# Projecting the next head between query tiles: two slivers of twelve matmuls instead of four of six

## What was changed

The four slivers of each query tile (two of the eight k-tiles each, six matmuls) become two slivers of four k-tiles (twelve matmuls). The sliver ahead of the first transposes and the one behind `output` go; the ones behind each group of transposes double. The number of matmuls is the same. In the last head, the condition for `out_products` is written anew and its place is the same.

```diff
@@ da_phase, tensor engine, head(h, u, first, last), per query tile n
                         scores(h, u, n + 1)
                     elif not last:
                         scores(h + 1, 1 - u, 0)
-                    if not last:
-                        piece(h + 1, n, (0, 1))
-                    elif n >= 2:
+                    if last and n >= 2:
                         out_products(n - 2)
...
                     turn_p(h, n, 0)
                     if not last:
-                        piece(h + 1, n, (2, 3))
+                        piece(h + 1, n, range(4))
                     turn_p(h, n, 1)
                     if not last:
-                        piece(h + 1, n, (4, 5))
+                        piece(h + 1, n, range(4, 8))
                     output(h, u, n)
-                    if not last:
-                        piece(h + 1, n, (6, 7))
                     if n == 0 and not first:
                         square_sum(h - 1, 1)
```

## What the kernel has to compute

```python
proj = h @ w_in
q, k, v, z = jnp.split(proj, [DA_WIDTH, 2 * DA_WIDTH, 3 * DA_WIDTH], axis=-1)
...
def block(qb):
    sc = jnp.einsum('bqhcd,bkhcd->bhcqk', qb, k, preferred_element_type=f32) * scale
    p = jax.nn.softmax(sc, axis=-1)
    p = p[:, :, 0] - lam * p[:, :, 1]
    return jnp.einsum('bhqk,bkhd->bqhd', p.astype(v.dtype), v)

o = _from_blocks(lax.map(block, _to_blocks(q)))
o = _rmsnorm(o, subln_g) * (1.0 - lambda_init)
o = o.reshape(b, s, DA_WIDTH) * jax.nn.silu(z)
```

## Where the time went without the edit

| | us |
|---|---|
| time, median of 3 (2954.78 to 2957.46) | 2955.66 |
| profiled execution, its own time | 2956.77 |
| span of the profile | 2955.0 |
| PE busy (95% of the span) | 2794.8 |
| DVE busy (51%) | 1501.6 |
| ACT busy (40%) | 1184.0 |
| POOL busy (32%) | 952.4 |

### One profiled run, no edit

How to read it: one execution, slowest core, us unless ns; L and a number is a source line. 1 busy time by engine, 2 the same in 40 slices (tenths; PEclk the granted TensorE clock), 3 DMA queues, 4 the chain that set the end, 5 groups by cost and what they waited for, 6 DMA issues and landing times. The chain is left out here.

```text
span 2955.0 us, 38622 instructions
## 1 busy us (share of the span) xinstructions
PE 2794.8 (95%) x14702; PEld 2300.1 (78%) x14702; DVE 1501.6 (51%) x1956; ACT 1184.0 (40%) x1962; POOL 952.4 (32%) x490
## 2 busy tenths in 40 slices
PE   7999999999999999979799999999799989999988
PEld 6787787688888888766577778777576878888876
DVE  6765665704454244456466565566633434444443
ACT  4133222424444244524345545545623434444331
POOL 4463452164444434330433323233031440000020
PEclk9999999999999999989899999999999999999999
DMA  4223323111011111031211111111041110000021
GB/s 166 85 78 127 122 72 127 72 50 37 29 36 30 43 30 29 29 122 43 67 43 36 44 30 43 30 43 36 8 157 36 50 45 13 8 15 8 15 86 57
DMA packets 57307, 162.36 MB, mean 55 GB/s; under 512 B 8400, under 2 KB 10064, under 8 KB 57168
## 3 DMA queue, kind: packets, MB, share of 16 engines
q1 hardware_dynamic: 49968, 134.17, 14.2%
q10 hardware_dynamic: 7200, 26.22, 2.8%
HBM read 133.99 MB, written 17.99 MB: 51 GB/s over the span
## 5 line engine op out<-in xcount | busy, mean ns | idle before, releaser
L108 POOL TENSOR_SCALAR w_hi<-w_raw 128x1024 fp32r<-128x1024 f32 x126 | 138.2, 1096 | 1434.4 <-PE pj L134 478.6
L110 POOL TENSOR_TENSOR w_lo<-w_raw,w_hi 128x1024 fp32r<-128x1024 f32 x126 | 312.4, 2480 | 19.4 <-issue 7.3
L1300 PE MATMUL pj<-x_hi,w_hi 128*128 128x512 f32 x672 | 279.0, 415 | 4.0 <-POOL w_lo L110 4.0
L1302 PE MATMUL pj<-x_hi,w_lo 128*128 128x512 f32 x672 | 263.1, 392 | 0.0
L1301 PE MATMUL pj<-x_lo,w_hi 128*128 128x512 f32 x672 | 262.8, 391 | 0.0
L132 PE MATMUL pj<-x_hi,w_hi 128*128 128x512 f32 x544 | 218.6, 402 | 3.3 <-DVE gate_cumsum L576 3.0
L1748 PE MATMUL pj<-x_hi,w_hi 128*128 128x512 f32 x480 | 211.1, 440 | 8.5 <-POOL w_lo L110 8.5
L134 PE MATMUL pj<-x_hi,w_lo 128*128 128x512 f32 x544 | 212.7, 391 | 0.0
L133 PE MATMUL pj<-x_lo,w_hi 128*128 128x512 f32 x544 | 212.6, 391 | 0.0
L1993 DVE TENSOR_REDUCE da_neg_max<-at 128x1 f32<-128x1024 f32 x128 | 150.6, 1217 | 84.6 <-PE at L1776 84.4
L1750 PE MATMUL pj<-x_hi,w_lo 128*128 128x512 f32 x480 | 190.7, 397 | 0.0
(11 more groups left out here) (366 smaller groups left out, 6627.9 us busy)
## 6 DMA issues: line engine op xcount, KB each, us to landing
w_raw<-w_slots SPq DMA_DIRECT2D x158, 512.0 KB, 3.5
o_t<-ada_t ACTq DMA_DIRECT2D x24, 512.0 KB, 3.6
ada_row<-ada_t ACTq DMA_DIRECT2D x24, 512.0 KB, 3.6
x_res<-o_t SPq DMA_DIRECT2D x24, 512.0 KB, 2.8
o_t<-x_res SPq DMA_DIRECT2D x24, 512.0 KB, 6.3
da_swapped<-da_raw SPq DMA_DIRECT2D x64, 128.0 KB, 2.3
o_t<-x_t SPq DMA_DIRECT2D x4, 1024.0 KB, 9.3
o_t<-x_t SPq DMA_DIRECT2D x8, 512.0 KB, 5.6
```

Of the source, the lines that this page charges most:

```text
L110: nc.gpsimd.tensor_tensor(g.w_lo[:, u, :], g.w_raw[:, u, :], g.w_hi[:, u, :], ALU.subtract)\
L1300: nc.tensor.matmul(proj(half), g.w_hi[:, u, w], g.x_hi[:, k, cols[half]], start=(k == 0), stop=False)
L1302: mm = nc.tensor.matmul(proj(half), g.w_lo[:, u, w], g.x_hi[:, k, cols[half]], start=False, stop=(k == KT - 1))
```

## Forecast, written ahead of the run

The prediction took TensorE to bound the kernel. From 2955.7 us it took off 7 for the joints and added 2 for waits, giving about 2951 us, with 2938 to 2969 in 8 of 10 cases.

## On the chip

Slower: a run takes 0.69% more time than it did.

The changed kernel takes 2975.46 us (median of 4 runs, 2974.59 to 2979.15) against 2955.8 us of the kernel before beside it: ratio 1.0069, 95% interval 1.0056 to 1.0083. It is slower by about 20 us. One of the ten runs of a kernel further down, with four slivers in turns 3, 4 and 5, took 4021.35 us at a granted clock of 0.649, and its median and ratio leave that run out.

The account below looks back on a forecast made before the run.

Parts of the forecast that it names:

- TensorE bounds the stage: Differential attention: TensorE runs nearly without a gap, a tile takes a little over 10 us, and the matmuls stay the same.
- The joints between kinds of matmul give 5 to 9 us: Sliver entries on TensorE: about 88 ns each, two of four go in 56 tiles, at most 9.9 us; 5 to 9 counted.
- Where VectorE sat idle before the next tile's scores came (36 of 54 tiles), p is ready without the cover: First transposes: in 36 of 54 tiles VectorE idled 2.0 us on average, so losing some 1.4 us of cover adds no wait.
- The tiles that are late cost 0 to 5 us more, since GpSimd's work starts earlier and leaves more of the combine alone: The other 18 tiles: GpSimd's split and rotations start some 2 us earlier, sparing the next combine; waits 0 to 5 us more.
- The way to the other side: First transposes: p late in all 18 tiles, 1.4 us each, 25 us against a gain of 7, about 2974 us; slower 0.27.

## Looking back

### Why the prediction was wrong

The change replaced four short slivers of projection matmuls in each query tile by two long ones, and I forecast 2951 us, in a range of 2938 to 2969. Measured were 2975.46 us against 2955.8. In what follows turn n is TensorE's work from the scores of query tile n+1 to the output of tile n, `p` is the matrix that VectorE makes of the two exponentials (the combine) and TensorE transposes, the maxima are VectorE's row maxima of the scores, the rotation is GpSimd's of the next head's q and k, `output` is the value products, and cover is the TensorE work that runs while another engine finishes what TensorE needs next. The stage has seven heads with projections, counted from 0, and each has eight turns.

*The main cause.* TensorE lost the cover that the short slivers gave to three waits in turns 3, 4 and 5 of each head. Its waits rose by 18.4 us: 10.4 us for `p` ahead of the first transposes (8.4 us in turn 3 before; after, 12.8 in turn 3 and 6.0 in turn 5), 5.1 us for ScalarE's squares ahead of the square sum in turn 3, and 2.9 us in turn 4 for the bank that square sum and transposes share. With the sliver ahead of the first transposes put back and the one behind `output` left away, the kernel took 2956.3 us, within 0.2% of the 2954.13 of the kernel before beside it; with the one behind `output` put back alone it took 2987.38 us. With four slivers in these three turns alone and two in the other five it took 2948.2 us.

*TensorE bounds the stage.* Right: each wait of it showed in the length of its turn.

*The joints between kinds of matmul give 5 to 9 us.* The direction was right and the size was off. The five turns of a head without such waits got 0.05 to 0.11 us shorter, 0.36 us together, which is 2.5 us in seven heads. In plain turns, by starts in the timelines, the projection matmuls went from 6.00 to 5.70 us, since half of the entries are gone, but most of that came back elsewhere: the first four transposes take 0.41 us to the next start where they took 0.35, and the value products 1.88 us to the scores where they took 1.70 us to a sliver.

*Where VectorE sat idle before the next tile's scores came (36 of 54 tiles), p is ready without the cover.* This held: the idle time was missing after tiles 3 and 5 of every head and after tile 0 of most, and only tiles 3 and 5 wait for `p` after the change.

*The tiles that are late cost 0 to 5 us more, since GpSimd's work starts earlier and leaves more of the combine alone.* This step failed: added waits were put at 0 to 5 us and measured 18.4, of which 10.4 are for `p` in these tiles. For tile 3 the rotation did start earlier, and the combine's last step fell from 1778 ns on average to 1607. But I looked only at the combine. Two other VectorE operations stand ahead of it in the queue, and the rotation now delays those, in head 5 from 0.74 and 0.69 us to 2.36 and 2.61. So `p` came 0.65 us sooner in that head, and 1.0 us on average, while the transposes came 1.5 us sooner, and the wait of turn 3 rose from 1.2 to 1.8 us on average. For tile 5 the second rotation started no earlier against VectorE's work (2.42 us after the maxima, 2.40 before) and still falls on the combine (its last step takes 3.24 us, as it took 3.26 before); `p` came no sooner, and turn 5 got a wait of 0.9 us where it had none. With GpSimd's rotation left out of the changed kernel, turn 3 fell from 13.75 to 11.75 us and turn 5 from 11.29 to 10.37: the rotation is what makes `p` late.

The Trainium skill bears on this, on the page "SBUF — State Buffer", section "Who interferes with whom": VectorE and GpSimd share one pair of ports, held for a whole instruction, and a VectorE operation with two inputs in SBUF contends with a GpSimd operation that reads SBUF, while a reduction does not. The trace agrees: the operations with two SBUF inputs were stretched, even one of a single column (2.11 us for 0.16), and the maxima, reductions that read PSUM, kept 1218 ns. The combine's scaling step, which reads one matrix, was stretched too (2.95 us for 0.74).

*What I left out.* I counted the first removed sliver's cover for `p` alone, and nothing for the second's. The sliver behind `output` had covered ScalarE's squares (5.1 us), and the one ahead of the transposes also the bank (2.9 us); together they are nearly half of the added waits, and neither stood in the prediction. The longer sliver between the two groups of transposes has an effect too that costs nothing here: ScalarE copies the second group later, and the second exponential stands behind that copy, so in head 5 `p` of tile 4, which no rotation delays, is ready 8.18 us after the start of its maxima where it took 6.80.

*The way to the other side.* I had named 2974 us, all 18 late tiles paying the full 1.4 us. The time is nearly that, by coincidence; the composition is not. Fourteen of 56 tiles wait for `p`, the wait grew by about 0.6 us in turn 3 and 0.9 in turn 5, not by 1.4, and the rest are the two waits on ScalarE.

### What to carry to other kernels

Filler work between dependent steps is worth what it covers, and that differs from tile to tile: before merging it, list for each place the latest thing that the next step waits for, in the worst tile and not on average. Merge where there is slack in every tile, and keep it split where a periodic extra (a rotation, a normalisation, a square sum) makes one tile late; here that took the change from about 20 us slower to about 6 us faster than before. When an engine's work moves earlier, look at the whole queue that it then meets, since a delay taken ahead of the critical operation counts as much as one within it.

### What the runs showed of the hardware that was not expected

A wait can cost more than its own length. In head 4 of the changed kernel the wait of 1.91 us for `p` in turn 3 was followed by a stretch in which the granted clock fell for a while to 1.2 GHz (windows of the kernel after: stretch, length, busy of PE, PEld, DVE, ACT and POOL, clock, DMA):

```profile
1857.30:1859.40 2.10, 0.25 (x4) 0.00 (x0) 2.02 (x4) 0.00 (x0) 0.06 (x1) 1.00 0.00 0
1859.40:1863.40 4.00, 3.94 (x13) 3.18 (x14) 2.27 (x3) 1.69 (x3) 0.00 (x0) 0.59 0.00 0
```

It cost 1.58 us (twelve matmuls in 4.43 us instead of 2.85). After a wait of 1.89 us in head 5 the clock stayed at 1.00. With only the sliver behind `output` put back, where turn 3 waits 2.5 to 2.9 us, the slow stretch was there in every head. The granted clock of whole executions shows it too: 0.974 to 0.976 in that kernel's four runs, 0.976 to 0.982 in the 24 of the kernel before beside it. What decides at waits of about 1.9 us was not settled.

GpSimd pays in the contention too: the high part of a weight split took 1096 ns on average before and 1318 after, and 2.1 us instead of 1.05 where it now meets VectorE's combine. It cost nothing here: TensorE waits for no split in this stage, before or after.
